# Value projections in a two-block transformer: 512 weight columns a product, tokens split over two units

## The edit

Each value block of 512 columns is loaded as two chunks of 512 rows (four feature tiles each) by 512 columns. Two units share both chunks: one makes the first 128 tokens, the other the second, each with 24 products that stream 512 weight columns. Both chunks are released by the second unit. The hybrid mixer's 1024 value columns become two such pairs; its 6 gate and 8 index columns are appended to the last feature unit as a product with 14 output rows, scaled, turned by two transposes on TensorE and copied to where the token units wrote them. Cross attention in the second block waits for both value units before its first values.

```diff
@@ -232,6 +232,7 @@
         rows_in = ft[:, 0:8, :].rearrange("p (t k) c -> p t (k c)", t=QT)
         rows_out, final_gain = rows_in, vt[:, 0, :]
         out_total, out_rs, out_rs2 = (stat[:, i, 0:QT] for i in range(3))
+        gate_in = wk[0:14, 7, 0:SEQ]
         prm = wk[:, 0:2, :].rearrange("p a (b c) -> p (a b) c", c=P)

         def C(name, lo=0, n=None):
...
@@ -358,6 +359,23 @@

         FULL = [(k, 0, P) for k in range(KT)]

+        def value_units(w, buf, segments, v0, post="token"):
+
+            halves, views = [], []
+            for half in range(2):
+                v, at, pieces = slot_view(4, 512), 0, []
+                for c0, x in segments:
+                    pieces.append((v[:, :, at:at + x], w[half * 512:(half + 1) * 512, c0:c0 + x].rearrange("(k p) c -> p k c", p=P)))
+                    at += x
+                c = chunk(CHUNK, pieces)
+                halves.append(c)
+                views.append(split_view(c, 4, 512))
+            units = [dict(chunk=halves[t], post=post, rows=t, dst=vt[:, t, v0:v0 + 512], n=512,
+                          mms=[(slice(0, 512), [([x[:, k, t * P:(t + 1) * P] for x in X[buf]], [v[:, k % 4, :] for v in views[k // 4]])
+                                                for k in range(KT)])]) for t in range(QT)]
+            units[0]["other"], units[1]["frees"] = halves[1], halves[0]
+            return units
+
         def enroll(units):


@@ -366,7 +384,8 @@
                 un["taker"], un["taken"] = ("lin_moved", number("plain") + 1) if un["post"] == "plain" else ("lin_free", number("taken") + 1)
                 un["ffn"] = n_of.get("ffn", 0)
                 un["gated"] = number("gated", 1 if un["post"] == "sigmoid" else 0) + 1
-                chunks[un["chunk"]]["release"] = ("lin_ready", un["u"] + 1)
+                for c in (un["chunk"], un.get("frees", un["chunk"])):
+                    chunks[c]["release"] = ("lin_ready", un["u"] + 1)
                 units_of.append(un)
             return [un["u"] for un in units]

@@ -413,11 +432,7 @@

         def values(w, buf, c0, n, v0, post="token"):

-            units = []
-            for at in range(0, n, COLS):
-                c, v = col_chunk(w, [(c0 + at, COLS)])
-                units.append(token_unit(c, v, buf, COLS, [(0, COLS, vt[:, :, v0 + at:v0 + at + COLS], 1.0)], post))
-            return units
+            return [un for at in range(0, n, 512) for un in value_units(w, buf, [(c0 + at, 512)], v0 + at, post)]

         def residual_part(w, buf, half, part):
             c, v, tiles = half_chunk(w, half * 512, part * 512)
@@ -573,7 +588,7 @@
             F = enroll([last_keys] + values(wkv, o, 512, 512, 0, "plain"))
             fill = {"pre": (F[1], F[0]), 0: (F[2], F[1]), 1: (F[2] + 1, F[2]), 2: (F[2] + 1, F[2] + 1)}
             moved = [(units_of[u]["taker"], units_of[u]["taken"]) for u in F]
-            attention("softmax", [large_head(b, 0, 4, h) for h in range(4)], fill=fill, keys_in={2: moved[0]}, values_in={0: moved[1], 2: moved[2]})
+            attention("softmax", [large_head(b, 0, 4, h) for h in range(4)], fill=fill, keys_in={2: moved[0]}, values_in={0: moved[2]})
             linear(residual_half(wo, b, 0), parts=parts_of_heads(n_of["att"] - 4), then=then, join=True)

         def ffn(norm, then, w_up, w_down, scale, conv_layer):
@@ -614,34 +629,24 @@
                     (0, [(0, 256)], [q_scale]), (2, [(256, 128), (1158, 128)], [q_scale]), (4, [(1286, 256)], [q_scale]),
                     (6, [(2702, 256)], [q_scale]), (8, [(2958, 128), (384, 128)], [q_scale, 1.0]), (10, [(512, 256)], [1.0]),
                     (12, [(1478, 256)], [1.0]), (14, [(1734, 128), (3022, 128)], [1.0]), (16, [(3150, 256)], [1.0]),
-                    (18, [(2630, 64), (2630, 64), (2118, 128)], [1.0]), (20, [(2246, 256)], [1.0]), (22, [(2502, 128)], [1.0])):
+                    (18, [(2630, 64), (2630, 64), (2118, 128)], [1.0]), (20, [(2246, 256)], [1.0]), (22, [(2502, 128), (1152, 6), (2694, 8)], [1.0])):
                 c, v = col_chunk(w, segments)
                 n = sum(x for _, x in segments) // P // len(scales)
                 for i, s in enumerate(scales):
                     at = tile + i * n
                     units.append(feature_unit(c, v, b, 0, FULL, i * n * P, n, "copy", ft[:, at:at + n, :], s))
                     units[-1]["tile"] = at
+            units[-1]["gate_rows"] = number("gate_cols") + 1
+            units[-1]["mms"].append((slice(SEQ, 2 * SEQ), [([x[:, k, P:P + 14] for x in v], [x[:, k, :] for x in X[b]]) for k in range(KT)]))

             of_tile = {t: un for un in units for t in range(un["tile"], un["tile"] + un["n"])}
-            first_token, width = len(units), 208
-            token_columns = ((768, 384, vt, 0, 1.0), (1152, 6, small, 0, 1.0), (1798, 320, vt, 384, 1.0),
-                             (2694, 8, small, 16, 8 ** -0.5 * HD ** -0.5), (3342, 320, vt, 704, 1.0))
-            for u0 in range(0, sum(part[1] for part in token_columns), width):
-                segments, dsts, start = [], [], 0
-                for col, n, dst, to, scale in token_columns:
-                    lo, hi = max(u0, start), min(u0 + width, start + n)
-                    if lo < hi:
-                        segments.append((col + lo - start, hi - lo))
-                        dsts.append((lo - u0, hi - u0, dst[:, :, to + lo - start:to + hi - start], scale))
-                        if dst is small and to == 0:
-                            gates_at = len(units)
-                    start += n
-                c, v = col_chunk(w, segments)
-                units.append(token_unit(c, v, b, dsts[-1][1], dsts))
+            first_token = len(units)
+            for v0, segments in ((0, [(768, 384), (1798, 128)]), (512, [(1926, 192), (3342, 320)])):
+                units += value_units(w, b, segments, v0)
             turned_tiles = ((3, 1), (4, 2), (12, 2), (14, 1), (18, 2), (20, 2), (22, 1))
             rope = dict(groups=[dict(tile=t, n=n, unit=of_tile[t + n - 1]) for t, n in turned_tiles],
                         at=first_token - 4, r0=number("rope_group", len(turned_tiles)))
-            gates = dict(cell=False, n=number("gates"), width=6, bias=gate_bias[:, 16 + 6 * l:22 + 6 * l], unit=units[gates_at], at=gates_at)
+            gates = dict(cell=False, n=number("gates"), width=6, bias=gate_bias[:, 16 + 6 * l:22 + 6 * l], unit=units[first_token - 1], at=first_token)
             linear(units, norm=norm, join=True, tokens=True, mem=dict(which=1, at=(3, 6)) if l == 0 else None, angle=l == 0, rope=rope, gates=gates)
             def gate(i):
                 us = enroll(features(w, b, 3662 + i * COLS, COLS, 2 * i, "sigmoid", dst=gt))
@@ -947,9 +952,12 @@
                 if un.get("heads") is not None:
                     eng.wait_ge(S["att_done"], un["heads"])
                 arrived(un["chunk"])
+                if un.get("other") is not None:
+                    arrived(un["other"])
                 bank_free(u)
-                for o, operands in un["mms"]:
-                    m = product(lin_bank[u % 2][:, o], operands, True, True)
+                for j, (o, operands) in enumerate(un["mms"]):
+                    rows = 14 if j and un.get("gate_rows") else P
+                    m = product(lin_bank[u % 2][0:rows, o], operands, True, True)
                 m.then_inc(S["lin_ready"], 1)

             def fill(st, slot):
@@ -1029,10 +1037,19 @@
                         m.then_inc(S["tok_norm"], 1)
                     if i >= 2 or (nm is None and parts is None):
                         unit(u)
+                    if st.get("gates") and i == st["gates"]["at"]:
+                        gate_columns(st["gates"])
                     if st.get("gates") and i == st["gates"]["at"] + 2:
                         gates(st["gates"])
                     if st.get("mem") and i in st["mem"]["at"]:
                         (mem_turn, mem_sums)[st["mem"]["at"].index(i)](st["mem"]["which"])
+
+            def gate_columns(st):
+
+                eng.wait_ge(S["gate_rows_scaled"], st["unit"]["gate_rows"])
+                for t in range(QT):
+                    m = eng.transpose(post_bank[1][:, t * 16:t * 16 + 14], gate_in[:, t * P:(t + 1) * P], ident[0:14, 0:14])
+                m.then_inc(S["gates_turned"], 1)

             def heads(st):
                 gs, g0, r0 = st["groups"], st["g0"], st["r0"]
@@ -1408,9 +1425,8 @@
                     if un["post"] != "plain":
                         continue
                     eng.wait_ge(S["lin_ready"], u + 1)
-                    if "dsts" in un:
-                        (a, b, dst, _), = un["dsts"]
-                        src = lin_bank[u % 2][:, :].rearrange("p (t c) -> p t c", t=QT)[:, :, a:b]
+                    if "rows" in un:
+                        dst, src = un["dst"], lin_bank[u % 2][:, :]
                     else:
```

(23 more changed lines are left out.)

## The program it belongs to

```python
# first block, per layer
qa, ka, va, qm, km, vm, om, gates = split_cols(h @ w_in, EV_SIZES)   # even layer; vm is 512 wide
qc, kc, vc, qd, kd, vd = split_cols(h @ w_in, OD_SIZES)              # odd layer; vc and vd are 512 wide
k, v = jnp.split(m @ w_kv, 2, axis=-1)                               # memory, v 512 wide
...
# second block: hybrid mixer, per layer
proj = h @ w_in
fox_qkv, fox_f, dsa_qkv, idx_q, idx_k, idx_w, sb_qkv, gates = jnp.split(proj, offsets, axis=-1)
log_f = jax.nn.log_sigmoid(fox_f + b_fgate)                          # fox_f: 6 columns
w_idx = idx_w * (N_IDX_HEADS ** -0.5) * (IDX_DIM ** -0.5)            # idx_w: 8 columns
# values: 384 (fox), 320 (dsa) and 320 (sb) columns, 1024 together
...
# second block: cross attention, per layer
k, v = jnp.split((mem_n @ w_kv).reshape(...), 2, axis=2)             # v 512 wide
```

## Baseline

| | before |
| --- | --- |
| time, median of 3 | 2294.79 us (2292.48 to 2295.53) |
| profiled execution | 2294.97 us |
| its span | 2293.2 us |
| mean granted TensorE clock | 0.984 |
| TensorE matmul busy | 2203.7 us, 96% |
| TensorE weight load busy | 2112.2 us, 92% |
| VectorE busy | 1504.9 us, 66% |
| ScalarE busy | 1108.0 us, 48% |
| GpSimd busy | 355.9 us, 16% |
| TensorE in the chain that ended last | 85% |

### One profiled run, no edit

One profiled execution on the slowest core, in us unless ns is written; L12 is line 12 of the kernel. 1 busy time (PEld: TensorE's weight loads), 2 busy tenths in 40 slices (PEclk: granted clock), 3 DMA queues, 4 the chain that ended last, 5 costly groups with the idle time before them and its releaser, 6 DMA issues.

```text
span 2293.2 us, 40427 instructions
## 1 busy us (share of the span) xinstructions
PE 2203.7 (96%) x17458; PEld 2112.2 (92%) x17458; DVE 1504.9 (66%) x2210; ACT 1108.0 (48%) x1335; POOL 355.9 (16%) x300
## 2 busy tenths in 40 slices
PE   8988999998799999999999999999999999999998
PEld 7777899997689999999988799999999998799998
DVE  6656787843578787567766657657656566657655
ACT  5345654544465445335646455335334456455333
POOL 2760000055000000000645120000000015320000
PEclk9989999999999999999999999999999999999999
DMA  8653355543245555546643354555555653355552
GB/s 280 181 165 111 111 188 198 176 158 117 92 131 168 200 174 189 189 166 184 195 143 104 124 182 163 195 176 184 184 184 167 175 166 105 117 171 169 185 184 92
DMA packets 316964, 375.13 MB, mean 164 GB/s; under 512 B 27255, under 2 KB 283011, under 8 KB 315635
## 3 DMA queue, kind: packets, MB, share of 16 engines
q1 hardware_dynamic: 311635, 354.88, 47.4%
q0 software_dynamic: 3424, 11.50, 1.8%
q10 hardware_dynamic: 1728, 6.17, 0.7%
HBM read 363.34 MB, written 9.18 MB: 162 GB/s over the span
## 4 chain that ended last, share of the span: by engine, by line
PE 85%; DVE 7%; ACT 3%; issue 2%; DMA 1%; SPq 1%; DVEq 0%; POOL 0%; ACTq 0%
PE banks L882 24%; PE banks L885 23%; PE banks L883 23%; PE banks L923 3%; PE banks L924 3%; PE banks L927 3%; DVE wlo L1843 2%; PE banks L1147 1%; DMA raw<-in_ev_w_in 1%; PE banks L1185 1%; ACT whi L1398 1%; PE banks L1171 1%; PE banks L1045 1%; SPq L760 1%; PE banks L892 0%
## 5 line engine op out<-in xcount | busy, mean ns | idle before, releaser
L882 PE MATMUL banks<-x_hi,wlo 128*128 128x256 f32 (+1 forms) x4344 | 1101.5, 286 | 18.2 <-DVE gt L1879 6.9
L883 PE MATMUL banks<-x_lo,whi 128*128 128x256 f32 (+1 forms) x4344 | 1092.3, 284 | 0.0
L1398 ACT ACTIVATE whi<-raw 128x2048 fp32r<-128x2048 f32 (+3 forms) x340 | 637.7, 1879 | 601.1 <-PE banks L885 551.8
L882 PEld LDWEIGHTS banks<-x_hi,wlo 128*128 128x128 f32 (+1 forms) x4344 | 838.4, 193 | 37.0 <-issue 19.8
L883 PEld LDWEIGHTS banks<-x_lo,whi 128*128 128x128 f32 (+1 forms) x4344 | 839.0, 193 | 0.0
L1843 DVE TENSOR_TENSOR wlo<-raw,whi 128x2048 fp32r<-128x2048 f32 (+4 forms) x290 | 652.3, 2260 | 120.6 <-ACT whi L1398 120.3
L885 PE MATMUL banks<-x_hi,whi 128*128 128x256 f32 x4344 | 687.9, 284 | 0.0
L885 PEld LDWEIGHTS banks<-x_hi,whi 128*128 128x128 f32 x4344 | 595.8, 193 | 3.2
L850 POOL TENSOR_TENSOR wlo<-raw,whi 128x512 fp32r<-128x512 f32 x192 | 251.7, 1347 | 1121.4 <-ACT whi L1398 1121.4
L923 PE MATMUL banks<-x_hi,wlo 128*128 128x256 f32 (+1 forms) x624 | 170.5, 305 | 13.9 <-DVE gt L1879 5.0
L924 PE MATMUL banks<-x_lo,whi 128*128 128x256 f32 (+1 forms) x624 | 163.9, 295 | 0.0
(11 more groups left out here) (264 smaller groups left out, 1939.0 us busy)
## 6 DMA issues: line engine op xcount, KB each, us to landing
raw<-in_ffn_w_gu SPq DMA_DIRECT2D x88, 1024.0 KB, 5.1
raw<-in_ffn_w_down SPq DMA_DIRECT2D x66, 1024.0 KB, 5.2
raw<-in_ffn_w_up SPq DMA_DIRECT2D x44, 1024.0 KB, 5.1
raw<-in_w_in SPq DMA_DIRECT2D x38, 1024.0 KB, 5.2
raw<-in_ca_w_kv SPq DMA_DIRECT2D x16, 1024.0 KB, 5.3
raw<-in_od_w_in SPq DMA_DIRECT2D x12, 1024.0 KB, 5.3
raw<-in_ev_w_in SPq DMA_DIRECT2D x10, 1024.0 KB, 7.4
raw<-in_ca_w_q SPq DMA_DIRECT2D x8, 1024.0 KB, 5.1
```

The lines of the kernel that those rows point to most:

```text
L882: eng.matmul(out, a[1], b[0], start=first and i == 0, stop=False, skip_group_check=True)
L883: eng.matmul(out, a[0], b[1], start=False, stop=False, skip_group_check=True)
L1398: eng.activation(whi[s % SETS][:, 0:ch["n"]], raw[i % SLOTS][:, 0:ch["n"]], ACT.Copy).then_inc(S["weights_hi"], 1)
```

## Expected

The prediction took TensorE's column stream to bound the kernel where the change acts. 11.5 us gained against 16.6 lost (8.8 hybrids, 6.8 cross attention, 1 other blocks) gave about 5 us slower, 2299.5 us, range 2287 to 2309.

## On the chip

New time over old: 1.0163, so slower.

The changed kernel takes 2331.69 us (median of four, 2330.27 to 2333.45); the kernel before took 2294.76 us beside it. The ratio is 1.0163, 95% interval 1.0148 to 1.0178: slower by 1.6%, 37 us. The profiled executions differ by the same amount: a span of 2329.6 us against 2293.2 us.

The account below looks back on a forecast made before the run.

Parts of the forecast that it names:

- Gain of 11.5 us from wider products and fewer hybrid products: Seven value blocks gain 6.7 us, two hybrid layers 4.8 us, at 0.220 us per 512-column product; sum 11.5 us.
- A rounding of 4.4 us in the open between the hybrids' two pairs: Both hybrids: second pair's fourth half chunk is rounded only after the first pair, TensorE idle 4.4 us; twice, 8.8 us.
- 3.4 us in each cross attention of the second block, from ScalarE waiting for the second value unit before it rounds: Second block's cross attention: rounding moves behind the second value unit, before work TensorE needs; 3.4 us, twice, 6.8 us lost.
- 1 us for the other five blocks, since attention or a running unit would cover them: The other five value blocks: slack from attention or a running unit, so 1 us lost in sum.
- No term for TensorE's clock: Where the change acts, granted clock was read as 1.00; no loss to a lower clock was counted.
- Transposes and copies of the gate columns hidden: Hybrid mixers: the gate columns' two transposes and copies fit under the next unit; no cost counted.

## Review

### Why the prediction was right or wrong

The main cause of the 37 us: a pair of wide units needs two weight sets out of three before it starts and keeps both until it ends, so roundings that used to run beside products now run while TensorE waits, and after such waits TensorE starts at half clock. With one chunk read for both halves of every pair, and the same wide products in the same order, the kernel took 2279.23 us instead of 2331.69: TensorE's idle time fell from 122.0 to 92.0 us (89.5 before the change) and its loss to the low clock from 45.3 to 24.1 us (28.8 before). That kernel also rounds and loads 11 chunks fewer, so it shows that the second chunk of a pair costs; that the cost is the wait for a set, and what is queued behind it, is read from the trace at the single waits below.

The forecast was 2299.5 us, 5 us slower, with 2287 to 2309; it came out at 2331.69, slower, but by seven times as much. (Its own terms, 11.5 us gained and 16.6 lost, add up to 2299.9.) The steps that failed are the 1 us for the blocks outside the hybrids and the second block's cross attentions, the missing term for the clock and, by less, the size of the gain. Step by step:

- *Gain of 11.5 us from wider products and fewer hybrid products:* a gain, but put too high. A 512-column product took 0.228 us rather than the 0.220 assumed; with it the same sum gives 7.3 us. TensorE's work at full clock fell by 12.6 us over the kernel (2174.9 to 2162.3), but that this is near 11.5 is luck: 6.8 us of it lie in the stretch from the start to the end of the even mixer (the first stage), where the work read 178.4 us before the change and 173.0 us in a kernel with that stage's old code. Behind the first stage, where 9 of the 11 pairs are, it fell by 5.7 us; the forecast's terms for these pairs add up to 9.6 us. With the pairs kept and 256 columns a product it was these 5.7 us higher again, and the kernel took 2333.94 us. The Trainium skill ("TensorE: Matmul & The Clock Gate", "Back-to-back issue gap") gives about 216 ns for isolated products of 512 columns and 131 ns for a stream of weight loads and products; here, with a weight load to each, 228 ns were measured, and the measurement decides.
- *A rounding of 4.4 us in the open between the hybrids' two pairs:* right. TensorE waited 4.43 us there in both hybrids, behind ScalarE's 1.9 and VectorE's 2.3 us. With only the hybrids changed the kernel took 2303.15 us, 8.8 us over the one before; by the forecast's terms (4.8 us gained, 8.8 lost) it would have been 4 us. In the hybrids of that kernel TensorE's work fell by 3.0 us instead of 4.8, idle time rose by 7.6 us, and 4.4 us more went to the low clock.
- *3.4 us in each cross attention of the second block, from ScalarE waiting for the second value unit before it rounds:* the mechanism was right, and so was its size in idle time, 3.7 us each. Moving that rounding behind attention's last copies brought each stage from 64.4 to 60.4 us; moving it only two slots, in front of those copies, brought it to about 64.1 us and gained nothing for the kernel.
- *1 us for the other five blocks, since attention or a running unit would cover them:* wrong, and the largest error. These blocks lie in the stretch from the start to the end of the even mixer and in the odd mixer, which became 4.1 and 10.2 us longer, with 8.6 and 8.2 us more idle time of TensorE. There the slack counted on was spent otherwise: in the odd mixer GpSimd needs 5 us for the subtraction, not VectorE's 2.3, and the pair's second chunk was not ready for 3.62 us; in the even mixer VectorE, in order, stood 6.11 us behind a rounding that waited for the last memory value unit, and TensorE 6.63 us for the probabilities behind it. With these and the cross attentions' blocks put back the kernel took 2303.15 us and the odd mixer its 185 us again (195 with the change).
- *No term for TensorE's clock:* the second error, missing from the sum altogether. 16.5 us of the 37 are lost to the lower clock, 14.3 of them behind the first stage. After 4.4 us of waiting the hybrid's next products ran at granted clock 0.50 for 3.2 us, 1.6 us lost; the cross attentions lost 1.6 to 1.7 us each, and 0 once the wait was shortened. Wide products are not needed for it: in the mixers and cross attentions behind the first stage it was 17.5 us before, 25.3 us with 256-column products in the same pairs, and 31.8 us with 512. Why the last two differ is open; part of it is the stretch named below.
- *Transposes and copies of the gate columns hidden:* nothing speaks against it. They are in the kernel of 2279.23 us too.

In sum, cost was put at 16.6 us and measured at 32.5 us of idle time and 16.5 us of low clock.

What stays open: in the first hybrid a further stretch of 9 us (1291 to 1300) ran at granted clock 0.50, far behind the changed units, and lost about 5 us; the longest wait in the 15 us before it is 1.0 us. The two kernels that differ from the changed one only in cross attention have the same stretch, with the same loss; the kernel before, the one with 256-column products in the pairs, the one with one chunk a pair and the one with only the hybrids changed don't. So it is no accident of one profile, but no run shows what brings it. Nor is it settled how much of each block is "two before the start" and how much "two until the end". The first stage varies by about 5 us between profiles of the same code, so its share of the loss is known to no better than that; the low clock is no steadier, as the kernel with only the hybrids changed lost 5.1 us to it in unchanged stretches that lost none before.

### What to carry to other kernels

When a change makes one consumer hold more of a small ring of buffers, count the buffers that can be refilled while it runs: here one of three, and the refill of 4.4 us came into the open wherever a second pair, or an in-order engine with other work queued, stood behind it. Take the refill time of the engine that does it in that stage (5 us on GpSimd, 2.3 on VectorE), and follow every in-order queue whose wait moves to a later event, to the end of what is queued behind. A new wait of 3.2 to 4.4 us on TensorE cost its own length here plus 1.6 to 2.2 us at half clock, so a gain of about 7 us spread over 11 blocks is lost to two of them.

### What was not expected of the hardware

- A product of 512 columns with its own weight load takes 0.228 us against 0.120 for 256: doubling the width saves only 0.012 us per pair, 5%.
- The clock came back at once and fully (0.50 to 1.00 at 1164.30, in the middle of a unit), and the products before it start 0.43 us apart, close to half the pace. The added loss to half clock was about half of the added waiting over the kernel, 16.5 us to 32.5 us.
- In cross attention a wait removed in one place (3.22 us) was made up by two of 0.66 and 1.59 us in another, with the same fall of the clock behind them.
